# Gate-up weights of an expert in one 8 MB load, and tokens in plain column order

## What was changed

The weight views give each partition eight consecutive rows of w_gu instead of four and four. From chunk 48 to 167 the four gate-up chunks of an expert come in one load into four slots, issued once all four are free; the down chunks remain a pair of 4 MB. The last 24 chunks come in single loads. The normed tokens are written in plain order and the gather takes every eighth column. The bias transposes stand behind `add_groups(1)`, and a filler on TensorE runs 4 times instead of 6.

```diff
--- before.py
+++ after.py
@@ -447,17 +447,15 @@
         return expert_slot(p).rearrange("p (k n) -> p k n", k=4)
 
     w_in_v = w_in[0].rearrange("(k p) n -> p k n", p=P)
-    w_gu_v = w_gu[0].rearrange("e (c p h k) f -> p e c h (k f)", p=P, h=2, k=2)
+    w_gu_v = w_gu[0].rearrange("e (p c k) f -> p e c (k f)", p=P, k=2)
     w_dn_v = w_down[0].rearrange("e (p h k) n -> p e h (k n)", p=P, h=2)
-    w_gu_wide = w_gu[0].rearrange("e (c p m) f -> p e c (m f)", p=P, m=4)
+    w_gu_wide = w_gu[0].rearrange("e (p c m) f -> p e c (m f)", p=P, m=4)
+    w_gu_all = w_gu[0].rearrange("e (p m) f -> p e (m f)", p=P)
     w_dn_wide = w_down[0].rearrange("e (p m) n -> p e (m n)", p=P)
 
-    def in_fours(v):
-
-        return v.rearrange("p (c q k) -> p c k q", c=2, k=4)
-
-    def in_tiles(v):
-        return v.rearrange("p (c k q) -> p c k q", c=2, k=4)
+    def in_tile(f):
+
+        return slice(f, D, KT)
 
     def hidden(w, half):
 
@@ -509,7 +507,7 @@
 
         def weights(ee, k):
             one = bass.ds(ee, 1)
-            src = w_gu_v[:, one, k // 2, k % 2, :] if k < 4 else w_dn_v[:, one, k - 4, :]
+            src = w_gu_v[:, one, k, :] if k < 4 else w_dn_v[:, one, k - 4, :]
             return src.rearrange("p a f -> p (a f)")
 
         def load_expert(n, it=None):
@@ -528,6 +526,16 @@
             dst = ring[:, LIES_AT[s]:LIES_AT[s] + 2, :]
             sp.dma_start(dst.rearrange("p s n -> p (s n)"), src.rearrange("p a f -> p (a f)")).then_inc(slot_in[s], 16)
             sp.sem_inc(slot_in[other], 16)
+
+        def load_gate_up(n, it=None):
+
+            e, s = n // PER_E, SLOT_AT[n % BODY]
+            one = bass.ds(e if it is None else it * UNROLL + e, 1)
+            dst = ring[:, LIES_AT[s]:LIES_AT[s] + 4, :]
+            sp.dma_start(dst.rearrange("p s n -> p (s n)"), w_gu_all[:, one, :].rearrange("p a f -> p (a f)"))\
+              .then_inc(slot_in[s], 16)
+            for k in range(1, 4):
+                sp.sem_inc(slot_in[SLOT_AT[(n + k) % BODY]], 16)
 
         def last_in_slot(n):
 
@@ -553,22 +561,25 @@
         for n in range(AHEAD, 2 * AHEAD):
             sp.wait_ge(chunk_done, last_in_slot(n) + 1)
             load_expert(n)
-        turns = (NE * PER_E - 2 * AHEAD) // BODY - 1
-        with sp.Fori(0, turns) as it:
-            for n in range(2 * AHEAD, 2 * AHEAD + BODY, 2):
-                sp.wait_ge(chunk_done, it * BODY + (last_in_slot(n + 1) + 1))
-                load_pair(n, it)
-        for n in range(2 * AHEAD + turns * BODY, NE * PER_E - 4, 2):
+        for n in range(2 * AHEAD, 2 * AHEAD + BODY, 2):
             sp.wait_ge(chunk_done, last_in_slot(n + 1) + 1)
             load_pair(n)
-        sp.wait_ge(chunk_done, last_in_slot(NE * PER_E - 4) + 1)
-        load_expert(NE * PER_E - 4)
+        turns = (NE * PER_E - 2 * AHEAD) // BODY - 2
+        with sp.Fori(0, turns) as it:
+            for n in range(2 * AHEAD + BODY, 2 * AHEAD + 2 * BODY, PER_E):
+                sp.wait_ge(chunk_done, it * BODY + (last_in_slot(n + 3) + 1))
+                load_gate_up(n, it)
+                sp.wait_ge(chunk_done, it * BODY + (last_in_slot(n + 5) + 1))
+                load_pair(n + 4, it)
+        for n in range(2 * AHEAD + (turns + 1) * BODY, NE * PER_E - 3):
+            sp.wait_ge(chunk_done, last_in_slot(n) + 1)
+            load_expert(n)
         for n in range(NE * PER_E - 3, NE * PER_E):
             sp.wait_ge(chunk_done, last_in_slot(n) + 1)
             if n == NE * PER_E - 2:
                 load_expert(n)
             else:
-                src, here = ((w_gu_v[:, NE - 1, 1, 1, :], last_gu_here) if n == NE * PER_E - 3 else
+                src, here = ((w_gu_v[:, NE - 1, 3, :], last_gu_here) if n == NE * PER_E - 3 else
                              (w_dn_v[:, NE - 1, 1, :], last_down_here))
                 for k in range(2):
                     half = slice(SLOT // 2 * k, SLOT // 2 * (k + 1))
@@ -643,8 +654,8 @@
             at = (slice(None), slice(i % 2 * k, i % 2 * k + k), slice(n // 2, n))
             pool.tensor_tensor(lo[at], half_raw(j)[at], hi.bitcast(F32)[at], ALU.subtract).then_inc(w_split_rest, 1)
         bank_full(pool, f"pv{HEADS - 1}")
-        pool.dma_start(gain[:, :].rearrange("p (c k) -> p c k", k=4),
-                       g_ffn[0].rearrange("(c p k) -> p c k", p=P, k=4)).then_inc(late_here, 16)
+        pool.dma_start(gain[:, :],
+                       g_ffn[0].rearrange("(p k) -> p k", p=P)).then_inc(late_here, 16)
         pool.dma_start(brt[:, :], b_router[0:1, :].to_broadcast([P, NE])).then_inc(late_here, 16)
         wr_v = w_router[0].rearrange("(k p) n -> p k n", p=P)
         for k in (0, KT // 2):
@@ -838,8 +849,7 @@
         bank_full(act, "o3")
         for t in range(TT):
             act.wait_ge(rstd_ready, 1 + t)
-            nc.scalar.activation(in_tiles(hn[:, t, :]), in_fours(x[:, t, :]), ACT.Copy, scale=tiny[:, 6 + t:7 + t])\
-              .then_inc(xn_ready, 1)
+            nc.scalar.activation(hn[:, t, :], x[:, t, :], ACT.Copy, scale=tiny[:, 6 + t:7 + t]).then_inc(xn_ready, 1)
         for t in range(TT):
             act.wait_ge(max_known, t + 1)
             nc.scalar.activation(weigh[:, t, :], lg[:, t, :], ACT.Exp, bias=ntop(t)).then_inc(weigh_ready, 1)
@@ -1699,6 +1709,7 @@
         turn_sum(3)
         add_groups(0)
         route(1)
+        add_groups(1)
         pe.wait_ge(bias_here, 16)
         take_bank(pe, "bgT")
         for b in range(2):
@@ -1706,9 +1717,8 @@
                 ins = nc.tensor.transpose(bank[0].rearrange("p (e a r b) -> p b r e a", e=NE, a=2, r=KT // 2)[:, b, r],
                                           bg_raw[:, 4 * b + r::KT], ident[0:2 * NE, 0:2 * NE])
         filled("bgT", ins)
-        add_groups(1)
         take_bank(pe, "count")
-        stay_busy(bank[2], 6)
+        stay_busy(bank[2], 4)
 
         pe.wait_ge(sel_ready, 1)
         pe.wait_ge(pos_sums, 2)
@@ -1726,7 +1736,7 @@
             b = (up_bank, turn_bank)[i]
             for k in range(4):
                 for t in range(TT):
-                    ins = mm(b[:, k * P:k * P + P], hn[:, t, (4 * i + k) * P:(4 * i + k) * P + P], su[:, t, :],
+                    ins = mm(b[:, k * P:k * P + P], hn[:, t, in_tile(4 * i + k)], su[:, t, :],
                              t == 0, t == TT - 1)
             ins.then_inc(gather_done, 1)
```

## What the kernel has to compute

```python
h = rms_norm(x, g_attn_norm)
x = x + token_mixer(h, ...)            # w_in, two attentions, gates, w_o
h = rms_norm(x, g_ffn_norm)
logits = h @ w_router + b_router       # 32 experts, top 4, softmax of the four
for e in range(32):                    # w_gu[e]: 1024 x 2048, 8 MB; w_down[e]: 1024 x 1024, 4 MB
    gu = h[tokens of e] @ w_gu[e] + b_gu[e]
    gate, up = min(gu[:, :1024], 7), clip(gu[:, 1024:], -7, 7)
    y = ((up + 1) * gate * sigmoid(1.702 * gate)) @ w_down[e] + b_down[e]
    x[tokens of e] += weight * y
out = rms_norm(x, g_final)
```

## Where the time went without the edit

| what | value |
|---|---|
| time, median of 3 runs | 1104.15 us (1104.01 to 1104.91) |
| the profiled execution's own time, its span | 1104.83 us, 1103.1 us |
| TensorE matmul busy | 1032.2 us, 94% |
| VectorE, ScalarE, GpSimd busy | 274.4, 265.3, 47.3 us |
| bytes moved, mean rate | 431.90 MB, 392 GB/s |
| the queue of weight loads, share of 16 engines' span | 92.3% |
| w_gu loads of 4 MB | 55, median 45.5 us from issue to landing |
| w_gu loads of 2 MB | 17, median 13.2 us from issue to landing |
| TensorE waits for w_gu loads between 300 and 1000 us | 8 times, 15.9 us in all, longest 2.7 us |
| SyncE issues of w_gu pairs near 370 us | 369.95 us, and the next until 377.09 us |

### One profiled run, no edit

How to read it: one execution, slowest core, us unless ns; L and a number is a source line. 1 busy time by engine, 2 the same in 40 slices (tenths; PEclk the granted TensorE clock), 3 DMA queues, 4 the chain that set the end, 5 groups by cost and what they waited for, 6 DMA issues and landing times.

```text
span 1103.1 us, 13356 instructions
## 1 busy us (share of the span) xinstructions
PE 1032.2 (94%) x5358; PEld 525.3 (48%) x5358; DVE 274.4 (25%) x533; ACT 265.3 (24%) x508; POOL 47.3 (4%) x96
## 2 busy tenths in 40 slices
PE   8999999999999999999999999898989999989897
PEld 6979997443434343434343434343434333343333
DVE  6477775211111111111111111111111011111113
ACT  5756655411111111111111121011111111111112
POOL 2052210100000000000000000000000000000000
PEclk9999999999999999999999999999999999999999
DMA  9842479999999999999999999999999999999993
GB/s 332 310 167 105 154 260 410 416 421 433 430 433 430 434 430 433 433 430 434 429 434 431 430 435 430 434 429 433 433 430 433 431 435 429 431 434 430 432 424 143
DMA packets 28393, 431.90 MB, mean 392 GB/s; under 512 B 2700, under 2 KB 3783, under 8 KB 14023
## 3 DMA queue, kind: packets, MB, share of 16 engines
q1 hardware_dynamic: 28000, 430.88, 92.3%
q0 software_dynamic: 288, 0.55, 0.3%
q10 hardware_dynamic: 70, 0.02, 0.0%
HBM read 430.39 MB, written 1.05 MB: 391 GB/s over the span
## 4 chain that ended last, share of the span: by engine, by line
PE 68%; DMA 24%; DVE 4%; ACT 2%; issue 1%; another core or an unknown queue 1%; SPq 0%; DVEq 0%; ACTq 0%
PE psum L1429 65%; DMA ring<-in_w_gu 22%; PE psum L1820 2%; DMA ring<-in_w_in 1%; DVE small L1344 1%; DVE small L1334 1%; DVE small L1345 1%; DVE small L1339 1%; ACT small L881 1%; PE psum L1585 0%; DVE small L1341 0%; ACT hn L841 0%; PE psum L1806 0%; ACT w L709 0%
## 5 line engine op out<-in xcount | busy, mean ns | idle before, releaser
L1429 PE MATMUL psum<-ring,x 128*64 128x512 f32 x2048 | 459.4, 602 | 19.1 <-DMA ring<-in_w_gu 18.5
L1429 PEld LDWEIGHTS psum<-ring,x 128*64 128x64 f32 x2048 | 161.2, 139 | 299.7 <-issue 293.3
L1429 PE MATMUL psum<-ring,small 128*64 128x512 f32 (+1 forms) x1056 | 228.3, 585 | 27.7 <-DVE small L1345 26.8
L1334 DVE TENSOR_TENSOR small<-psum,small 128x512 f32<-128x512 f32 x31 | 21.5, 692 | 548.0 <-PE psum L1820 548.0
L1429 PEld LDWEIGHTS psum<-ring,small 128*64 128x64 f32 (+1 forms) x1056 | 78.5, 136 | 165.3 <-issue 160.8
L881 ACT ACTIVATE small<-psum 128x512 f32<-128x512 f32 x62 | 33.6, 594 | 373.3 <-PE psum L1429 373.3
L892 ACT ACTIVATE x<-psum 64x512 f32<-64x512 f32 x62 | 36.6, 591 | 263.2 <-PE psum L1429 262.5
L1429 PE MATMUL psum<-h_hi,w 128*128 128x256 f32 x384 | 78.7, 294 | 1.9 <-DVE w L984 1.1
L1429 PE MATMUL psum<-x,small 128*128 128x512 f32 x136 | 65.3, 605 | 0.0
L1429 PEld LDWEIGHTS psum<-h_hi,w 128*128 128x128 f32 x384 | 61.9, 191 | 3.2 <-issue 1.7
L1429 PE MATMUL psum<-small,hn 128*128 128x128 f32 x512 | 59.9, 275 | 0.4 <-ACT hn L841 0.4
(11 more groups left out here) (249 smaller groups left out, 650.4 us busy)
## 6 DMA issues: line engine op xcount, KB each, us to landing
ring<-in_w_gu SPq DMA_DIRECT2D x55, 4096.0 KB, 45.5
ring<-in_w_down SPq DMA_DIRECT2D x27, 4096.0 KB, 42.7
ring<-in_w_gu SPq DMA_DIRECT2D x17, 2048.0 KB, 13.2
ring<-in_w_down SPq DMA_DIRECT2D x9, 2048.0 KB, 13.0
ring<-in_w_in SPq DMA_DIRECT2D x7, 2048.0 KB, 17.5
ring<-in_w_o SPq DMA_DIRECT2D x2, 2048.0 KB, 7.8
ring<-in_w_fox_out SPq DMA_DIRECT2D x1, 2048.0 KB, 7.8
ring<-in_w_mla_out SPq DMA_DIRECT2D x1, 2048.0 KB, 8.7
```

The lines of the kernel that those rows point to most:

```text
L1334: nc.vector.tensor_tensor(gt, turned_view[0], bias(it, u, 0), ALU.add).then_inc(gate_read, 1)
L1429: return nc.tensor.matmul(o, lhsT, rhs, start=start, stop=stop, skip_group_check=True)
```

## Expected

The prediction took the expert-weight stream to bound the kernel from about 150 us on; TensorE's late start at expert 27 gave 1105.5 us, less 5 for larger loads, plus 0.5 for the gather: 1101.0 us, range 1094 to 1108.

## Measured

New time over old: 1.031, so slower.

The kernel after takes 1138.29 us (median of 4 runs, 1137.32 to 1139.2) against 1104.08 us for the kernel before beside it. The ratio is 1.031, 95% interval 1.0293 to 1.0328: slower by 34 us. The profiled execution took 1139.03 us, its span is 1137.3 us.

A forecast was written before the change was run, and what follows sets the result against it.

The forecast's parts named there:

- the gather's strided weights for TensorE add under 1 us: In the gather's matmuls on TensorE: reading weights with a step costs under 1 us, entered as 0.5 us.
- the budget: Per two experts in the steady stretch: TensorE needs 54.03 us, the weight stream 58.3 us, so TensorE catches up and waits.
- The rest of the sum: Whole kernel: 1105.5 us from TensorE's late start, less 5 for larger loads, plus 0.5 for the gather, giving 1101 us.
- the end: After expert 27's gate-up lands near 957.8 us: three experts of 27.0 us, then 66.6 us, ending at 1105.5 us.
- The 8 MB loads save a fixed cost: In the weight stream: twenty 8 MB loads replace forty of 4 MB, saving 0.3 us each, 5 to 6 us over twenty.
- From expert 27 on TensorE runs without a wait for a load to the end.: On TensorE after the landing near 957.8 us: unstalled work of three experts at 27.0 us, then 66.6 us, to 1105.5.
- The first 8 MB load doesn't run the stream dry.: In the weight stream: the first 8 MB load is issued near 377 us, with work queued until about 385.
- Pieces 64 KB apart might be read slower.: Rival in the weight stream: rate doesn't rise or falls, TensorE's late start stays, 1107 us; slower was given 0.26.

## Afterwards

### Why the prediction was wrong

The prediction was 1101.0 us with a range of 1094 to 1108; measured were 1138.29 us, 34 us slower than before.

**The cause.** The tokens now lie in plain order, and so the gather reads TensorE's weights from every eighth word. The weight load goes from 192 to 334 ns and the matmul from 275 to 401 ns, 32 records for two experts, 4.0 us. Two experts take TensorE 58.05 us instead of 54.03, about what the stream needs for them (58.2), and TensorE, which starts behind the stream and used to catch up 4 us in every two experts, never catches up: it is the limit from the first expert to the last. The balance closes: 64.4 us more in the gather, less 18.5 us of waits for transfers that are gone, less 10.9 us in the gate-up matmuls, of which some had run at a lowered clock before (459.4 against 448.5 us), is 35 us, and the span grew by 34.2. With the tile order put back and everything else of the change left in, the kernel took 1101.22 us, 0.9976 of before. With only the plain order and a gather at a step of 4 words put into the kernel before, it took 1135.13 us. With the tile order and the old loads put back, so that of the change mainly the weight views were left, it took 1104.09 us, 0.9998 of before. So neither load sizes nor weight views are part of the loss, nor are the moved bias transposes and the shorter filler, which both of these kernels have.

**The step that failed** is "the gather's strided weights for TensorE add under 1 us". They added 64.4 us of matmul time, 4.0 us in every two experts, and 37.1 us to the kernel (1138.29 against 1101.22 us with the tile order put back). The prediction has no row for this term. The comparison that I gave for it afterwards set the weight loads of the transposes of the gate-up result, which step by 4 words and take 211 ns, beside 192 ns for the gather. Those are different kinds of load: a transpose has one load for each that is written, a matmul of the gather two. The same transpose with adjacent words takes 142 ns in the same trace, so a cost of 69 ns for the step could be read there. In the transposes it doesn't show in the matmul (median 284 ns with the strided load, 300 without). In the gather nearly all of it does, although its load of 192 ns was 83 ns shorter than its matmul of 275: at a step of 8 words the load grew by 142 ns and the matmul by 126. The Trainium skill, page "TensorE: Matmul & The Clock Gate", section "Back-to-back issue gap", says that in a stream of weight loads and matmuls the spacing is set by the two together; the gather's rows agree: a matmul takes 275 ns with a load of 192, and 401 with one of 334.

**A second gap was the budget.** The prediction sets 54.03 us of TensorE for two experts against 58.3 us of the stream, and doesn't ask what a cost in the gather does to the 4.3 us between them. This slack was already spent: TensorE starts its experts at 200 us, behind the loads that lie in the ring, and needs the slack to catch up. In the kernel before, its first wait for a load ends at 695.6 us:

```profile
695.61 7.09 PE L1429 MATMUL psum<-ring,x 128*64 128x512 f32 x32 [1.49 <-DMA ring<-in_w_gu]
```

From 200 to 694 us it gains some 4.2 us in each of 8.5 pairs of experts, so it starts about 36 us behind, by estimate from these figures. With 4.0 of the 4.3 us taken away it never catches up, and the cost is paid nearly in full.

**The rest of the sum came out near, by luck.** Without the strided gather, 1101.22 us were measured where the sum gives 1101. Three errors cancel: the 8 MB loads saved 2.4 us and not 5; the end took 4.1 us less than I had; and the sum is in the time of the span (1103.1 us before), while the device time of the same execution is 1.7 us longer (1104.83).

- *The 8 MB loads save a fixed cost, 0.3 us a load and 5 to 6 us in all.* Too large, and worked out wrong: two 2 MB loads of 5.05 us less one 4 MB load of 9.71 are 0.4 us, 8 us over twenty. With the tile order put back and the 8 MB loads left in, two experts apart the gate-up loads land at 897.25 and 955.39 us, 58.14 us. In the kernel before, with 4 MB loads, it is 58.26 and 58.30 us, by landings at 928.64, 986.90 and 1045.20 us:

```profile
879.43 49.21 DMA ring<-in_w_gu
928.64 0.14 issue
...
937.59 49.32 DMA ring<-in_w_gu
986.90 0.14 issue
```

Expert 27's gate-up lands at 955.39 us where I had 957.8: 2.4 us gained, not 5. I had read the fixed cost from 415 GB/s in a stretch with 2 MB loads, early in the ring's use. The kernel with the tile order put back has 2 MB loads again at its end, at full share, and there they run at 427 GB/s:

```profile
1000.00:1060.00 60.00, 56.96 (x275) 22.50 (x275) 10.93 (x19) 7.91 (x16) 0.00 (x0) 1.00 1.01 427
```

By that rate two loads of 2 MB take 0.1 us more than one of 4 MB. What else held the early stretch down was not tried.
- *From expert 27 on TensorE runs without a wait for a load to the end.* Right with the tile order put back, but it took 143.6 us where I had 147.7. I had used two gate-up halves (two of an expert's four gate-up chunks, 32 matmul records) of 8.80 us, the half after the last wait in the kernel before. That one ran at a lowered clock: 0.91 was granted from 1040 to 1060 us, and 1.00 with the new loads and the tile order. At the full clock a half takes 7.11 us, also right after a wait (at 724.67 us in the kernel before, after a wait of 1.16 us). That is 3.4 of the 4.1 us.
- *The first 8 MB load doesn't run the stream dry.* With the tile order put back, the share stays 1.01 at 434 GB/s from 320 to 420 us: right. In the measured kernel the share fell to 0.97 at 410 GB/s, as TensorE freed slots later.
- *Pieces 64 KB apart might be read slower.* They are not: 432 GB/s and 1104.09 us with the new views, the old loads and the tile order.

### What to carry to other kernels

Before moving a permutation from a copy that runs once into an operand that TensorE reads again and again, look at the step in words of the weight operand, and price it from a row with the same shape and the same number of passes, one strided and one not. A weight load that is shorter than the matmul beside it need not have that difference as room to grow: here the matmul grew by 126 ns where the load grew by 142. An engine that is behind the bounding stream needs its slack to catch up, so a cost that fits into the slack of the steady state can still be paid in full. Here the layout wanted for 64 KB loads is to be had with the tile order kept in the one copy, and is worth 0.24%.

### What the runs showed of the hardware

- The time of TensorE's weight load in float32, 128 columns, against the step between words: 192 ns at step 1, 197 at 2, 328 at 4 and 334 at 8. The matmul behind it took 275, 281, 397 and 401 ns. The cost comes between 8 and 16 bytes, and is nearly the same at 32; a step of 3 words was not tried.
- The Trainium skill, page "SBUF — State Buffer", section "Door 1: The DMA port swizzle", tells of lines of 16 bytes, of which each must be hit at least twice for full rate. The steps of 2 words (two hits a line, 5 ns) and of 4 words (one hit, 136 ns) agree with that. The same passage has four float32 words as the step that is still free; for weight loads the measured 328 ns decides against it.
- Loads of 64 KB a partition went out in packets of that size (2,560 packets for the twenty loads), yet hardly faster than 32 KB ones: 434 against 432 GB/s between 320 and 420 us, with the tile order in both.
- After short waits of TensorE for a load, its clock sometimes fell, and the length of the wait alone doesn't decide it. A gate-up half took 7.09 us at the full clock and 8.78 us otherwise. Two rows of the kernel before, with the wait in brackets:

```profile
753.91 7.09 PE L1429 MATMUL psum<-ring,x 128*64 128x512 f32 x32 [2.67 <-DMA ring<-in_w_gu]
...
1045.34 8.78 PE L1429 MATMUL psum<-ring,x 128*64 128x512 f32 x32 [2.58 <-DMA ring<-in_w_gu]
```

In the kernel before five of nine such waits, of 2.27 to 2.63 us, were followed by a slow half (the granted clock was 0.57 from 987 to 991 us), and four, of 1.06 to 2.67 us, were not. With the tile order and the old loads two of twelve were (2.63 and 2.57 us). With the tile order and the new loads none of thirteen was, all of 2.0 us at most. The mean granted clocks of these executions are 0.991, 0.994 and 0.998. What decides between them was not tried.
